# Compressed-cache pooling products moved from units 5 to 12 to units 7 to 14 of the projection

### Which function is being tuned?

```python
# one combined projection, 3352 columns, of 520 tokens
xn = rms_norm(x, norm1_g[l]);  pr = xn @ w_in[l]
n_q = rope(rms_norm(n_q, q_norm_g));  c_k, s_k, w_k likewise      # statistics per head
# compressed branch: each block of 32 cached tokens becomes one key and one value
def compress(k, w_pos, w_phi):
    kb = k.reshape(b, -1, 32, g, d)
    return einsum('bnjgd,jd,de->bnge', kb, w_pos, w_phi)
```

### What does the change do?

The first unit behind which items are pooled becomes 7 in place of 5. All places that count from it move with it: the pooling products from units 5 to 12 to units 7 to 14, ScalarE's copy of the pooled items from unit 13 to 15, the mapping from unit 14 to 16, and the copy of the mapped items from unit 15 to 17. Nothing else is changed.

```diff
-        C_ITEMS, C_FROM = 2 * NB, 5
+        C_ITEMS, C_FROM = 2 * NB, 7
```

### Where does the old version spend its time?

One profiled execution on the slowest core, in us unless ns is written; L12 is line 12 of the kernel. 1 busy time (PEld: TensorE's weight loads), 2 busy tenths in 40 slices (PEclk: granted clock), 3 DMA queues, 4 the chain that ended last, 5 costly groups with the idle time before them and its releaser, 6 DMA issues. The chain is left out here.

```text
span 1899.7 us, 24949 instructions
## 1 busy us (share of the span) xinstructions
PE 1741.6 (92%) x9202; PEld 1395.9 (73%) x9202; DVE 879.5 (46%) x1705; ACT 517.2 (27%) x1309; POOL 567.9 (30%) x750
## 2 busy tenths in 40 slices
PE   6899978878889999999999998787889899999998
PEld 5788754445678888888877887444548788888887
DVE  4248265753454434343324645556435444444433
ACT  2112243546422201111111223354562221111102
POOL 0466111732122221222308451047112222121313
PEclk8899987989899999999999998788898999999999
DMA  6651041526422222222255113036281122222223
GB/s 213 222 178 45 1 125 57 203 108 228 106 89 89 89 84 75 76 78 88 89 192 208 67 45 100 25 124 242 81 251 46 45 89 89 89 89 89 89 89 134
DMA packets 107961, 210.25 MB, mean 111 GB/s; under 512 B 28160, under 2 KB 37168, under 8 KB 103360
## 3 DMA queue, kind: packets, MB, share of 16 engines
q1 hardware_dynamic: 92976, 141.52, 22.2%
q0 software_dynamic: 13824, 67.12, 10.1%
q10 hardware_dynamic: 1040, 0.00, 0.0%
HBM read 199.93 MB, written 17.06 MB: 114 GB/s over the span
## 5 line engine op out<-in xcount | busy, mean ns | idle before, releaser
L550 PE MATMUL ps<-xt,ring 128*128 128x260 f32 x1536 | 354.3, 390 | 8.8 <-DVE xt L708 8.8
L550 PEld LDWEIGHTS ps<-xt,ring 128*128 128x128 f32 x1536 | 294.8, 194 | 55.4 <-issue 9.9
L2197 ACT ACTIVATE scr<-ps 128x260 f32<-128x260 f32 x108 | 41.8, 387 | 355.9 <-PE ps L2093 229.3
L2197 ACT ACTIVATE tt<-ps 128x260 f32<-128x260 f32 x108 | 41.8, 387 | 354.9 <-PE ps L2093 236.2
L644 ACT ACTIVATE tt<-ps 128x520 f32<-128x520 f32 x48 | 28.9, 603 | 311.2 <-PE ps L550 311.2
L728 DVE TENSOR_REDUCE big<-tt 128x128 f32<-128x1024 f32 x32 | 61.0, 1932 | 104.8 <-POOL tt L789 55.9
L1509 DVE TENSOR_REDUCE small<-ps 128x1 f32<-128x512 f32 (+3 forms) x128 | 56.8, 485 | 94.3 <-PE ps L1353 94.3
L2139 POOL TENSOR_TENSOR x_fm<-x_fm,scr 128x260 f32<-128x260 f32 x60 | 50.7, 845 | 159.0 <-DVE scr L2352 54.1
L2139 POOL TENSOR_TENSOR x_fm<-x_fm,tt 128x260 f32<-128x260 f32 x58 | 47.9, 825 | 166.1 <-DVE tt L2352 71.2
L2029 PE MATMUL ps<-big,ring 128*128 128x260 f32 x384 | 92.4, 383 | 0.0
L2039 PE MATMUL ps<-big,ring 128*128 128x260 f32 x384 | 92.3, 383 | 0.0
(11 more groups left out here) (430 smaller groups left out, 3562.9 us busy)
## 6 DMA issues: line engine op xcount, KB each, us to landing
ring<-in_w_up SPq DMA_DIRECT2D x16, 2048.0 KB, 8.2
ring<-in_w_down SPq DMA_DIRECT2D x16, 2048.0 KB, 7.8
ring<-in_w_in SPq DMA_DIRECT2D x15, 2048.0 KB, 8.9
ring<-in_state_win_k SPq DMA_DIRECT2D x2, 2048.0 KB, 8.3
ring<-in_state_win_v SPq DMA_DIRECT2D x2, 2048.0 KB, 12.1
ring<-in_w_out SPq DMA_DIRECT2D x4, 1024.0 KB, 6.6
ring<-in_w_out SPq DMA_DIRECT2D x8, 512.0 KB, 9.4
out_s_win_k<-in_state_win_k SPq DMA_DIRECT2D x2, 2044.0 KB
```

The source lines that it names most:

```text
L550: ins = pe.matmul(self.ps[:, 2 * (u % 2) + half, 0:H], w[:, k, f * P:(f + 1) * P], self.xtv[:, k, half * H:(half + 1) * H], start=(k == 0) ...
L2197: act.activation(tmp(u, j), bank(u, 0), ACT.Copy).then_inc(done, 1)
```

### How fast was the old version?

| | |
|---|---|
| time, median of 3 runs | 1904.75 us (1897.15 to 1907.94) |
| the profiled execution | 1901.49 us, span 1899.7 us |
| TensorE busy | 1741.6 us (92%) |
| VectorE, ScalarE, GpSimd busy | 46%, 27%, 30% |
| granted TensorE clock, mean | 0.939 |
| projection's products (L550), both layers | 354.3 us busy |

### What was predicted before the run?

TensorE was taken to bound the projection; per layer, later statistics, less 0.6 us to spare, plus 0.4 us last pooling pair and 2.1 us slow unit gave 2.4 and 6.2 us, 8.6 in all: 1913 us expected, between 1904 and 1919.

### What happened to the run time?

New time over old: 1.0039, so close to no change.

The kernel with the change takes 1914.28 us (median of 20 runs, 1907.06 to 1918.93), against 1905.68 us before in the same comparison. The ratio is 1.0039, with a 95% interval of 1.0026 to 1.0052: slower by about 8 us. The profiled execution took 1912.35 us, its span 1910.6 us.

What follows compares the result with a forecast made beforehand.

Steps and rivals of the forecast that it cites:

- The first stall and the slow unit behind it: TensorE at the first pooling products: idle time and the slow following unit both vanish, gaining about 9.9 and 6.1 us.
- The statistics start 0.5 and 4.3 us later: Head statistics on VectorE, behind the last sums: start 0.5 us later in the first layer, 4.3 us in the second.
- TensorE has 0.6 us to spare at the turning back of unit 13: TensorE, waiting for ScalarE's copies, had only 0.6 us to spare; arriving earlier, it now waits about 10 us per layer.
- A slow unit behind the wait: TensorE after the new wait at turning unit 13 back: a unit runs slow again, costing about 2.1 us per layer.
- 2.4 and 6.2 us, 8.6 us in all: Net delay of the projection's end: 2.4 us in the first layer, 6.2 us in the second, 8.6 us together.
- The strongest way to the other side: If unit 13's turning back needn't follow the statistics, both gains stay: about 1890 us; over 0.5% faster was given 0.07.

### Why was the prediction right?

The measured outcome is a slowdown by 0.4%, about 8 us of 1906 us. **Its main cause: pooling two units later makes the last sums later, and with them the head statistics, on which ScalarE and through it TensorE stand.** A sum waits for the pooling of the item two before it, and VectorE takes the statistics after all sums. TensorE lost a stall of 10.0 us, both layers together, at the first pooling products, and got one of 10.0 us in each layer where it turns unit 13 back to token order. With six buffers for the sums in place of two, and TensorE's order left as the change has it, that wait vanished and the kernel took 1893.06 us against 1907.02 us before, 0.7% faster. The same buffers without the later pooling made no measured difference (ratio 1.0009, interval 0.9990 to 1.0029).

Point by point:

- *The first stall and the slow unit behind it go: 9.9 and 6.1 us.* Right. With six buffers, where nothing is given back, the projection is 9.7 and 5.9 us shorter from unit 5 to unit 21.
- *The statistics start 0.5 and 4.3 us later.* Right in size. The logarithm that follows them starts 1.18 us later in the first layer and 11.80 us later in the second. But the whole projection started later after the change: its unit 5 by 0.59 us in the first layer, by 7.41 us in the second, by the first layer's own delay and the rest of the kernel. That leaves 0.6 and 4.4 us.
- *TensorE has 0.6 us to spare at the turning back of unit 13, so an earlier TensorE stands for about 10 us.* Right: 10.04 and 10.05 us. TensorE came early and ScalarE came late, and the wait is the sum of both less the 0.6 us: counted from the start of unit 5, TensorE came 9.96 and 6.18 us earlier, ScalarE's logarithm 0.59 and 4.39 us later. The 0.6 us are read from the timelines before, second layer, of ScalarE:

```profile
1082.39 0.73 ACT L631 ACTIVATE big<-ps 128x512 f32<-128x512 f32 x2
```

  and of TensorE:

```profile
1083.77 0.71 PE L536 MATMUL ps<-cst,tt 128*128 128x128 f32 x5
```

  ScalarE is through at 1083.12 us and TensorE starts at 1083.77 us. So the wait is longer than the stall it replaces, although it costs only what ScalarE is late plus the slow work behind it.
- *A slow unit behind the wait: 2.1 us a layer.* Right in its size, but the unit alone makes up only 1.3 and 1.0 us of it; the rest is the turning back and the last pooling pair, which run slow too. The steps from the turning back to the next unit are 1.09 and 0.71 us where 0.55 and 0.37 us are usual, and the unit itself takes 8.49 and 8.13 us against 7.18 us: 2.2 us and 1.8 us. The view of the windows gives the granted clock, in the last column but two; with the change, the wait, the stretch behind it and the one after that, first layer:

```profile
149.00:159.07 10.07, 0.03 (x2) 0.71 0.00 0
159.07:170.00 10.93, 10.93 (x48) 0.80 0.01 2
170.00:178.00 8.00, 8.00 (x42) 1.00 0.75 262
```

  The clock falls within the wait, to a mean of 0.71. Behind it TensorE's first two steps take twice their usual time (1.09 and 0.71 us against 0.55 and 0.37 us): it starts at the lower of its two levels, 1.2 GHz, and the means of 0.80 and then 1.00 say that it comes back to 2.4 GHz within the stretch. The Trainium skill, "TensorE: Matmul & The Clock Gate", Part 1, says likewise that the engine falls to the lower level when idle and rises with work; the trace agrees.
- *2.4 and 6.2 us, 8.6 us in all.* The projection lost 2.65 and 6.08 us, 8.7 us together; the medians differ by 8.6 us. That the medians agree so closely is partly luck, as the interval of the ratio spans 5 to 10 us.
- *The strongest way to the other side, both gains kept and about 1890 us,* asked for a turning back that doesn't stand behind the statistics. The change didn't give it. Statistics early enough did: the six buffers brought 1893 us.

The size of the step mattered as much as its direction. Pooling one unit later removed the same stall: 1899.8 us, 0.45% faster than before, with 2.0 us of wait left at unit 13. Before, VectorE had idled 7.1 us ahead of the statistics, until columns that TensorE brings. With the stall gone these columns came earlier, and sums one unit later used up that idle time: counted from unit 5, the logarithm came 7.0 and 3.2 us earlier than before. With two units of delay it came 0.6 and 4.4 us later.

It also matters what is late, not only who hands it on. With ScalarE's logarithm moved behind unit 14, the wait at unit 13 went, and 5.57 us of wait per layer appeared in unit 19, where TensorE needs the keys that GpSimd scales with the same statistics; the kernel took 1909.47 us, no better than before (ratio 1.0013).

### What carries over to other kernels?

Before a consumer is moved later to escape a stall, follow its release backwards: the producers that wait for its buffers move with it, and so does all that stands behind them in their engines' orders. Read the slack of each wait that the bounding engine passes without stopping (here 0.6 us), since it will arrive there earlier by all that it gains, and the idle time on the other engines of that path (here 7.1 us ahead of the statistics), which a delay may use up at no cost. Where a move later and more buffers are both to be had, try the smallest move that clears the stall, or break the back-pressure with buffers; the buffers alone gained nothing here, the move alone lost, and both together gained 0.7%.

### What did the runs show of the hardware?

Equal waits had unequal costs. With pooling from unit 6, TensorE idled 2.00 us in the first layer and 2.01 us in the second at the same place; the unit behind took 7.18 us in the one and 8.87 us in the other, and the granted clock of the stretch behind the wait was 1.00 and 0.81. In the second layer the clock had not fallen during the wait: it was 1.00 there, the turning back behind it took its usual step of 0.58 us, and the clock was at 0.50, the lower level of 1.2 GHz, from 1085 to 1087 us, about 2 us after the work had begun again at 1083.1 us. So the cost of a slow unit behind a short wait is not fixed by its length in this kernel; what decides it was not tried.

The rest of the kernel scatters by as much as the change moves. From unit 21 of the first layer to unit 5 of the second it took 785.3 us in the profile before, 789.4 us after the change, and 794 to 798 us in the profiles of the four variants tried beside it, though none of the work there was changed. The kernel before has the least of the six, so its profile is a favourable one to compare single profiles with. Part of it shows in the granted clock: 0.99 from 480 to 940 us in the profile before, 0.97 from 483 to 947 us in that after. Each is one execution, and why they differ stays open.
